# Query and key norm reordered with folded tables, context tiles combined on GpSimd, query panels first

## The edit

The latent tiles 0 and 1 are combined on VectorE as before. For the context tiles 2 and 3 ScalarE now weighs both expert rows and GpSimd does two additions and a multiplication per tile. TensorE runs all four query panels ahead of the transposes of the context tiles, and the keys and the values now lie in two banks each instead of one half of four. Tables of cos and sin times the gain (times the scale, for the queries) are built on VectorE ahead of the split of panel p; the separate multiplication with the gain goes away for the rotated rows, and the rotation multiplies full rows by the two tables. The splits of p+6, p+7 and p+8 on VectorE move behind the keys; on ScalarE p+6 comes after the root of the queries and p+7 and p+8 after the values, which are now copied in one instruction. Two semaphores of another stage are merged into one, in hunks left out here.

```diff
@@ -276,6 +276,7 @@
         window = w(R3 + 3072, 512).rearrange("p (t n) -> p t n", t=2)
         rope_a = w(R3, 1024)
         rope_b = w(R3 + 1024, 1024)
+        rope_cs = w(R1 + 2048, 512).rearrange("p (i t x) -> p i t x", i=4, t=2)
         sq2 = w(R2, 2048)
         s2 = w(R1, 1024).rearrange("p (b n) -> p b n", b=2)
         p2 = w(R1 + 1024, 1024).rearrange("p (b n) -> p b n", b=2)
...
@@ -1160,12 +1161,12 @@
                         mm = product(ps[:, 2 * t, 0:256], hT4(kk, t), at(hi3(slot(p)), slice(None), kk, slice(None)),
                                      kk == 0, kk == KD - 1)
                 mm.then_inc(panel_done, 1)
-                norm_T(10, 1)
                 for q in range(1, 4):
                     rows_product(p + q, hT4, 2, lambda t: ps[:, 2 * t + q // 2, (q % 2) * 256:(q % 2) * 256 + 256])
+                norm_T(10, 1)
                 pe.wait_ge(hT_lo, BANK0[11])
                 for q in range(2):
-                    rows_product(p + 4 + q, hT4, 4, lambda t: ps[:, 4 + t, q * 256:q * 256 + 256])
+                    rows_product(p + 4 + q, hT4, 4, lambda t: ps[:, 4 + 2 * q + t // 2, t % 2 * 256:t % 2 * 256 + 256])
                 pe.wait_ge(qk2_ready, 1)
                 for b in range(4):
@@ -1176,7 +1177,7 @@
                     mm.then_inc(qkt_ready, 1)
                 pe.wait_ge(qk2_ready, 2)
-                pe.wait_ge(v2_ready, 4)
+                pe.wait_ge(v2_ready, 1)
                 for h in range(4):
                     for t in range(4):
                         mm = pe.transpose(ps[:, 4 + h, t * P:(t + 1) * P],
...
@@ -1625,11 +1626,16 @@
                                   y_dram.rearrange("(r c) n -> r (c n)", c=4)[t * P:(t + 1) * P, :]).then_inc(yg_landed[t], 16)
                 def weigh_first(t):
                     act.wait_ge(yg_landed[t], 16 * (m + 1))
-                    y1 = yg[t][:, 0, :]
+                    y1, y2 = yg[t][:, 0, :], yg[t][:, 1, :]
+                    if t >= 2:
+                        act.activation(y2, y2, ACT.Copy, scale=gates[:, 1, t:t + 1])
                     act.activation(y1, y1, ACT.Copy, scale=gates[:, 0, t:t + 1]).then_inc(y1_ready, 1)
                 def square_combined(t):
-                    act.wait_ge(combined, t + 1)
+                    if t < 2:
+                        act.wait_ge(combined, t + 1)
+                    else:
+                        act.wait_ge(context_combined, t - 1)
                     return square(10, xres[:, t, :], 0, D, t)
                 if m == 0:
@@ -1645,6 +1651,7 @@
                     weigh_first(3)
                     evict(10, 0)
                     split(G0["odd"] + 1)
+                    split(G0["odd"] + 2)
                     square_combined(2)
                     square_combined(3).then_inc(sums_ready, 1)
                     root(STEP[10, 1], 2, 2)
@@ -1653,27 +1660,25 @@
                 p = G0["odd"]
                 act.wait_ge(x_ready, 10)
                 spread_rows(1, 2, g_rows, (0,), gate_landed)
+                split(p + 3)
                 evict(10, 1)
-                split(p + 2)
                 act.wait_ge(row_ready, TILE0[11])
                 load(w(R3 + 3072, 512), consts("window"), dftl_landed)
-                split(p + 3)
                 split(p + 4)
                 split(p + 5)
                 act.wait_ge(panel_done, p + 4)
                 act.activation(sq2, psf[:, 0:4 * BANK], ACT.Square).then_inc(sq_ready, 1)
-                split(p + 6)
-                split(p + 7)
                 act.wait_ge(qks_ready, 5)
                 act.activation(std[:, 0:32], ss[:, 0:32], ACT.Sqrt, bias=eps[:, 0:1], scale=1 / HD).then_inc(qkstd_ready, 1)
-                act.wait_ge(panel_done, p + 6)
-                act.activation(sq2[:, 0:1024].rearrange("p (t n) -> p t n", t=4), ps[:, 4:8, 0:256],
-                               ACT.Square).then_inc(sq_ready, 1)
-                for t in range(4):
-                    act.copy(v2[:, t, :], ps[:, 4 + t, 256:512]).then_inc(v2_ready, 1)
-                split(p + 8)
+                split(p + 6)
+                act.wait_ge(panel_done, p + 5)
+                act.activation(sq2[:, 0:1024], psf[:, 4 * BANK:6 * BANK], ACT.Square).then_inc(sq_ready, 1)
                 act.wait_ge(qks_ready, 6)
                 act.activation(std[:, 0:16], ss[:, 0:16], ACT.Sqrt, bias=eps[:, 0:1], scale=1 / HD).then_inc(qkstd_ready, 1)
+                act.wait_ge(panel_done, p + 6)
+                act.copy(w(R3 + 2048, 1024), psf[:, 6 * BANK:8 * BANK]).then_inc(v2_ready, 1)
+                split(p + 7)
+                split(p + 8)
                 for b in range(4):
                     t, j = divmod(b, 2)
                     act.wait_ge(qkt_ready, 4 + b + 1)
...
@@ -2396,6 +2401,15 @@
                     dve.wait_ge(modb_landed, MODB[2])
                     dve.scalar_tensor_tensor(scale_cols[:, :, :], scale_cols[:, :, :], 1.0,
                                              gain_cols[:, 7, :].unsqueeze(1).to_broadcast([P, 2, KD]), ALU.add, ALU.mult)
+                    for i, (g, scale) in enumerate(((rows2[:, 0:HD], HD ** -0.5), (rows2[:, HD:2 * HD], 1.0))):
+                        gh = g.rearrange("p (a h n) -> p a h n", a=2, h=2)
+                        for j, f in enumerate(("cos", "sin")):
+                            for t in range(2):
+                                turn_t = rope_cs[:, 2 * i + j, t, :].rearrange("p (a h n) -> p a h n", a=2, h=2)
+                                angles = k(f)[:, t * 32:(t + 1) * 32].rearrange("p (a n) -> p a n", a=2)
+                                for half in range(2):
+                                    dve.scalar_tensor_tensor(turn_t[:, :, half, :], angles, scale, gh[:, :, half, :],
+                                                             ALU.mult, ALU.mult)
                     dve.drain()
                     split(G0["odd"])
@@ -2422,40 +2436,30 @@
                 combine(1)
                 if m == 0:
                     stats(0)
-                    combine(2)
                     hT_rest(10, 0)
                     split(G0["odd"] + 1)
-                    combine(3)
+                    split(G0["odd"] + 2)
                     stats(1)
                 dve.drain().then_inc(x_ready, 1)
-            def rope(rows, nh, t):
-
-                v = rows.rearrange("p (h x) -> p h x", h=nh)
-                cos = k("cos")[:, t * 32:(t + 1) * 32].rearrange("p (a n) -> p a n", a=2)
-                sin = k("sin")[:, t * 32:(t + 1) * 32].rearrange("p (a n) -> p a n", a=2)
-                A4 = rope_a.rearrange("p (c a h n) -> p c a h n", c=2, a=2, h=16)
-                B4 = rope_b.rearrange("p (c a h n) -> p c a h n", c=2, a=2, h=16)
-                for a in range(2):
-                    c = cos[:, a, :].unsqueeze(1).to_broadcast([P, nh, 16])
-                    s = sin[:, a, :].unsqueeze(1).to_broadcast([P, nh, 16])
-                    x1, x2 = v[:, :, 32 * a:32 * a + 16], v[:, :, 32 * a + 16:32 * a + 32]
-                    dve.tensor_tensor(A4[:, 0, a, 0:nh, :], x1, c, ALU.mult)
-                    dve.tensor_tensor(A4[:, 1, a, 0:nh, :], x2, s, ALU.mult)
-                    dve.tensor_tensor(B4[:, 0, a, 0:nh, :], x1, s, ALU.mult)
-                    dve.tensor_tensor(B4[:, 1, a, 0:nh, :], x2, c, ALU.mult)
-                dve.drain()
-                for a in range(2):
-                    x1, x2 = v[:, :, 32 * a:32 * a + 16], v[:, :, 32 * a + 16:32 * a + 32]
-                    dve.tensor_tensor(x1, A4[:, 0, a, 0:nh, :], A4[:, 1, a, 0:nh, :], ALU.subtract)
-                    dve.tensor_tensor(x2, B4[:, 0, a, 0:nh, :], B4[:, 1, a, 0:nh, :], ALU.add)
+            def rope(x, turned, cos, sin):
+
+                shape = [P, x.shape[1], HD]
+                n = x.shape[1] * HD
+                xc, xs = (v[:, 0:n].rearrange("p (h x) -> p h x", x=HD) for v in (rope_a, rope_b))
+                half = lambda v, i: v.rearrange("p h (a i n) -> p h a i n", a=2, i=2)[:, :, :, i, :]
+                dve.tensor_tensor(xc, x, cos.unsqueeze(1).to_broadcast(shape), ALU.mult)
+                dve.tensor_tensor(xs, x, sin.unsqueeze(1).to_broadcast(shape), ALU.mult)
+                dve.drain()
+                dve.tensor_tensor(half(turned, 0), half(xc, 0), half(xs, 1), ALU.subtract)
+                dve.tensor_tensor(half(turned, 1), half(xc, 1), half(xs, 0), ALU.add)
                 dve.drain()
             def odd():
                 p = G0["odd"]
+                split(p + 3)
                 hT_rest(10, 1)
-                split(p + 2)
-                for x in (3, 4, 5, 6, 7):
+                for x in (4, 5):
                     split(p + x)
                 dve.wait_ge(sq_ready, 5)
@@ -2465,33 +2469,29 @@
                 q3 = w(R0, 2048).rearrange("p (h n) -> p h n", n=HD)
                 dve.tensor_tensor(q3, psf[:, 0:2048].rearrange("p (h n) -> p h n", n=HD), spread(rs[:, 0:32], [P, 32, HD]), ALU.mult)
                 dve.drain()
```

(57 more changed lines are left out.)

## What the kernel has to compute

```python
# after the first mixture of experts (4 tiles of 128 rows: 2 latent, 2 context)
x = x + gate * (y_first * g1 + y_second * g2)          # "combine"
h = modulate(rms_norm(x), shift, scale)                # shift and scale per stream
# attention: 16 query heads, 4 key/value heads of 64; queries for latent rows only
ql = apply_axial_rope(rms_norm_2(hl @ w_qkv[:, :1024], q_g), cos, sin) * 64 ** -0.5
kl = apply_axial_rope(rms_norm_2(hl @ w_k, k_g), cos, sin); vl = hl @ w_v
kc = rms_norm_2(hc @ w_k, k_g);                             vc = hc @ w_v
p  = softmax([ql kl' + window mask, ql kc', sink])          # 16 heads x 2 query tiles
y  = (p_loc @ vl + p_ctx @ vc) @ w_o
def apply_axial_rope(x, cos, sin):   # pairs x1, x2 of 16 values, two axes
    return [x1 * cos - x2 * sin, x1 * sin + x2 * cos]
```

## The kernel as it stood

| | |
|---|---|
| time, median of 3 (lowest, highest) | 2698.47 us (2697.34, 2700.31) |
| profiled execution: its time, its span | 2696.59 us, 2694.7 us |
| mean granted TensorE clock | 0.923 |
| PE busy | 2296.3 us (85%) |
| DVE busy | 1057.0 us (39%) |
| ACT busy | 717.5 us (27%) |
| POOL busy | 195.0 us (7%) |
| DMA | 686.93 MB, mean 255 GB/s |
| chain that ended last | PE 52%, DMA 21%, issue 12%, DVE 8%, ACT 2% |

### One profiled run, no edit

One profiled execution on the slowest core, in us unless ns is written; L12 is line 12 of the kernel. 1 busy time (PEld: TensorE's weight loads), 2 busy tenths in 40 slices (PEclk: granted clock), 3 DMA queues, 4 the chain that ended last, 5 costly groups with the idle time before them and its releaser, 6 DMA issues.

```text
span 2694.7 us, 35690 instructions
## 1 busy us (share of the span) xinstructions
PE 2296.3 (85%) x13982; PEld 1607.6 (60%) x13982; DVE 1057.0 (39%) x1643; ACT 717.5 (27%) x968; POOL 195.0 (7%) x339
## 2 busy tenths in 40 slices
PE   8999689989999589999849888888469869888885
PEld 7888478889888488887843333333365633333332
DVE  5555545555555455563551100110567531100111
ACT  4334433333344333342111001000335311001000
POOL 1001000000001000000001111111000001111110
PEclk9999789999999699999959999999788979999998
DMA  9775128747755067742269999999530279999996
GB/s 337 255 235 170 52 88 284 255 156 250 258 181 174 11 225 257 243 136 96 60 235 386 403 407 409 407 408 412 196 112 1 76 307 398 409 412 410 416 415 259
DMA packets 243209, 686.93 MB, mean 255 GB/s; under 512 B 29530, under 2 KB 168810, under 8 KB 188944
## 3 DMA queue, kind: packets, MB, share of 16 engines
q1 hardware_dynamic: 213584, 642.82, 64.0%
q10 hardware_dynamic: 15856, 22.24, 2.5%
q0 software_dynamic: 13648, 20.16, 2.4%
HBM read 682.70 MB, written 21.07 MB: 261 GB/s over the span
## 4 chain that ended last, share of the span: by engine, by line
PE 52%; DMA 21%; issue 12%; DVE 8%; ACT 2%; DVEq 2%; POOLq 1%; ACTq 1%; POOL 1%; SPq 0%
DMA expert_ahead<-in_w 15%; PE ps L692 13%; PE ps L693 13%; PE ps L694 13%; PE ps L1042 5%; DMA expert_rows<-work,row_of_slot_col 2%; DMA raw<-in_w 2%; PE ps L706 2%; PE ps L733 2%; DVE w_lo L1729 1%; PE ps L1060 1%; DMA router_rows<-work 1%; PE ps L1192 1%; PE ps L1207 1%; ACT w_hi L1249 1%
## 5 line engine op out<-in xcount | busy, mean ns | idle before, releaser
L1729 DVE TENSOR_TENSOR w_lo<-raw,w_hi 128x2048 fp32r<-128x2048 f32 x180 | 411.5, 2290 | 413.3 <-ACT w_hi L1249 413.1
L1249 ACT CAST w_hi<-raw 128x2048 fp32r<-128x2048 f32 x180 | 342.4, 1905 | 443.9 <-PE ps L694 421.3
L692 PE MATMUL ps<-t_hi,w_hi 128*128 128x256 f32 (+1 forms) x1568 | 455.6, 291 | 4.7 <-DVE w_lo L1729 4.6
L693 PE MATMUL ps<-t_lo,w_hi 128*128 128x256 f32 (+1 forms) x1568 | 453.7, 289 | 0.0
L694 PE MATMUL ps<-t_hi,w_lo 128*128 128x256 f32 (+1 forms) x1568 | 451.1, 288 | 0.0
L2368 DVE COPY work<-ps 128x512 f32<-128x512 f32 x64 | 44.3, 692 | 825.0 <-PE ps L1060 825.0
L692 PE MATMUL ps<-w_hi,t_hi 128*128 128x256 f32 (+1 forms) x1088 | 350.9, 322 | 16.5 <-DVE t_lo L1729 12.2
L693 PE MATMUL ps<-w_lo,t_hi 128*128 128x256 f32 (+1 forms) x1088 | 351.5, 323 | 0.0
L694 PE MATMUL ps<-w_hi,t_lo 128*128 128x256 f32 (+1 forms) x1088 | 351.4, 323 | 0.0
L1042 PE MATMUL ps<-raw,work 128*64 128x512 f32 x512 | 254.0, 647 | 68.9 <-DMA raw<-in_w 56.4
L692 PEld LDWEIGHTS ps<-t_hi,w_hi 128*128 128x128 f32 x1568 | 296.4, 189 | 24.5 <-issue 13.5
(11 more groups left out here) (340 smaller groups left out, 2485.7 us busy)
## 6 DMA issues: line engine op xcount, KB each, us to landing
expert_ahead<-in_w SPq DMA_DIRECT2D x188, 1024.0 KB, 27.1
raw<-in_w SPq DMA_DIRECT2D x128, 1024.0 KB
work<-in_w SPq DMA_DIRECT2D x60, 1024.0 KB, 27.3
work<-in_w_mod SPq DMA_DIRECT2D x32, 1536.0 KB, 6.5
raw<-in_ffn_w_gate SPq DMA_DIRECT2D x44, 1024.0 KB, 8.8
raw<-in_ffn_w_up SPq DMA_DIRECT2D x44, 1024.0 KB, 9.8
raw<-in_ffn_w_down SPq DMA_DIRECT2D x44, 1024.0 KB, 5.0
raw<-in_w_in SPq DMA_DIRECT2D x18, 1024.0 KB, 5.3
```

The costliest lines, as they stand in the source:

```text
L692: pe.matmul(dst, a[0], b[0], start=start, stop=False)
L693: pe.matmul(dst, a[0], b[1], start=False, stop=False)
L1249: act.copy(slot(j)[0], src).then_inc(w_hi_ready, 1)
L1729: return dve.tensor_tensor(dst, src, hi.bitcast(F32), ALU.subtract)
```

## A guess before measuring

The prediction took VectorE to set the end, its query reduction queued behind a waiting split. Earlier queries and a shorter key chain bring the first score 18 us earlier: 2698.5 - 18 = 2680.5 us, range 2674 to 2690.

## Timing with the edit

The kernel needs nearly the same time, 0.42% less.

The changed kernel takes 2686.2 us (median of 5 runs, 2684.01 to 2687.57) against 2697.8 us (median of 5) for the kernel before: 11.6 us less, ratio 0.9958 with a 95% interval of 0.9946 to 0.9970. The forecast was 18 us less.

A forecast was written before the change was run, and what follows sets the result against it.

The forecast's parts named there:

- the reduction of the query squares: On VectorE, behind a split waiting for a key/value panel: would start near 1971 instead of 1986.21, 15 us earlier.
- the GpSimd tiles have some 15 us of slack: Context tiles combined on GpSimd: claimed to have some 15 us to spare, with no cost charged.
- its unlikely way to a slower kernel: GpSimd passes slow VectorE beside them, context transposes 20 us late, TensorE at lower clock: about 2702; chance of slower 0.03.
- the new panel order: TensorE finishes the query panels before transposing the context tiles: their end near 1957, 13 us earlier.
- The gain multiplication of the queries: On VectorE after the query reduction: 2.29 us goes, rotation about equal, query done near 1986 against 2004.
- the key chain: Key work on VectorE after the queries: waits for nothing, needs 11.5 us instead of 13.5, done about 1997.5.
- about 2005: First score work on VectorE, after transposes, copies and three splits: about 2005 against 2023.4, 18 us earlier.
- near 1992: End of the two key/value panels on TensorE (192 matmuls, 22.5 us): near 1992, roughly as before.
- This should reach the end whole: From first score to kernel end: the 18 us carry through, as the second mixture's expert weight stream moves along.

## Afterwards

### Why the kernel became 11.6 us faster and not 18

**The main cause is that three splits moved back in the queues of VectorE and ScalarE.** The forecast said that the reduction of the query squares stood behind a split which waits for a key/value panel (it ran at 1986.21 though the squares had begun at 1970.58), and that this order bound the stage. That was right: with nothing but the splits of the first three output panels (p+6 to p+8) moved behind the keys, the kernel before went from 2697.47 to 2686.31 us, and the changed kernel takes 2686.2. The stretch from the low half of the first query panel, p, to the first score fell from 111.29 to 100.51 us. That the whole change gives no more than this one part of it is because its other parts cancel: the tables and the new order gained some us, and the work given to GpSimd lost them again.

**The step that missed: "the GpSimd tiles have some 15 us of slack".** The forecast gave the two context tiles to GpSimd at no cost, because their rows are needed late. They are: the six passes were over at 1936.38, and ScalarE first read the rows at 1942.39 without having waited for them.

```profile
1942.39 1.06 ACT L1261 ACTIVATE work<-x_rows 128x1024 f32<-128x1024 f32 x1
```

But the forecast charged nothing for what the passes do to VectorE meanwhile. The small instructions that turn the sums of squares into row scales took 0.94, 1.94, 2.18 and (a pair) 2.75 us instead of 0.17, 0.16, 0.17 and 0.60, each held until a GpSimd pass of 2.34 to 2.73 us ended. The first transposes began at 1931.71 us. With the context tiles back on VectorE, which then does 7.5 us more work there, they began at 1925.59, the first score came 7.47 us sooner after the low half of panel p, the expert stream 6.51 us sooner, and the kernel took 2679.34 us, 6.9 us less. So the missing term is some 7 us. Its size is surer in the traces than in the times: the five runs spread over 10 us, the intervals of the ratios to the kernel before (0.9931 to 0.9958 and 0.9946 to 0.9970) overlap, and 2.9 us of the difference between the two profiled executions lie behind the start of the expert stream, where nothing was changed. That the passes and not the data make the delay is shown apart from that: with six additions on GpSimd whose result nobody uses put beside that kernel, it took 2690.28 us, some 8 to 11 us more (ratio 0.9964 to 0.9983). The forecast had named this blocking, but only as its unlikely way to a slower kernel, with the context transposes 20 us late, rather than as a term of the sum.

**The forecast leaned on the new panel order, which gave little.** It placed the end of the query panels 13 us earlier, near 1957, and the reduction 15 us earlier in consequence. With the tiles back on VectorE the context transposes, which follow the query panels, began at 1957.46, as forecast. But counted from the low half of panel p the reduction came 14.8 us earlier in that kernel and 13.7 us earlier in the one with nothing but the splits moved, whose panels have the old order: only 1 us of it is the order's. The squares were done at 1967.68, and VectorE was still busy with the context tiles' low halves and two splits until 1970.99.

**The tables and the new order.** The gain multiplication of the queries (2.29 us) goes, and the key chain was put 2 us shorter. In the traces the tables, added to the moved splits, take the stretch from 100.51 to 97.65 us. Most of that is the shorter key chain; the time saved on the queries goes into a longer wait for the squares of the keys, 7.87 instead of 4.00 us. Queries first with the keys' own banks take the stretch on to 93.46 us. The kernel with moved splits and tables took 2681.84 us, and with everything but the GpSimd work 2679.34, beside different runs of the kernel before; their ratios to it, 0.9948 and 0.9945, differ by less than their intervals. So the worth of order and banks, about 3 us by the traces up to the expert stream, isn't shown by the times. Undoing only the tables in the changed kernel gave 2687.55 us, 1.4 us more, which is within the intervals too.

**The first score "about 2005" was met by two errors that cancel.** With the tiles back on VectorE it came at 2005.12. The forecast had VectorE's keys done about 1997.5, and from there transposes, copies and VectorE's three splits. In fact VectorE's keys were done at 1994.47, 3 us sooner, and the rest took 10.65 instead of 7.5 us, on another path. The key/value panels ended at 1994.3 and not "near 1992": TensorE idled 7.82 us ahead of them, and from 1969 to 1972 it ran at a granted clock of 0.50 (1.2 GHz), with a matmul every 0.21 instead of 0.12 us. Then ScalarE copied the values, cast the two splits that the change puts next in its queue (3.70 us), and only then copied the transposed queries and keys, for which TensorE's first score waited 5.11 us. So the kernel keeps on ScalarE the fault that it mends on VectorE. Moving these two splits behind the copies was not tried. That 2679.34 us lies within 1.2 us of the forecast's 2680.5 is in part luck.

**"This should reach the end whole"** was nearly right. In the changed kernel the first score came 11.38 us earlier, the expert stream 10.30, the end of the span 10.6; 1.0 us of the 11.38 stood in the trace before the stretch of the change began. The 1.1 us between first score and stream are given back in the score loop (125.87 against 124.79 us). Over all eight traces the loop took 123.91 us at a granted clock of 0.96 in its early part, 124.79 at 0.84, 125.48 to 125.89 at 0.80 or 0.81, and 126.61 and 126.83 at 0.68. That the clock makes the difference was read from the traces and not tested.

### What to carry to other kernels

Look first at what stands ahead of an instruction in its engine's queue: a piece of work for a later stage that waits for a slower engine costs everything behind it, and moving three such pieces, on two engines, was worth as much here as the whole change. Look at every engine's queue for it, the one behind the new bottleneck too. Work handed to GpSimd beside VectorE isn't free for VectorE, even when the tile has slack: price every SBUF-to-SBUF VectorE instruction of the critical chain at up to one GpSimd pass, above all a chain of tiny ones. Putting the passes later helps only if no such instruction waits there: with GpSimd held back until the row scales were done the kernel took 2688.16 us, no less than the changed kernel, because the subtractions of the low halves were held instead (three pairs took 7.1 us longer).

### What the runs showed of the hardware

- A GpSimd addition or multiplication of 128 x 1024 in fp32 takes 2.34 to 2.41 us undisturbed, against 1.23 us on VectorE. The Trainium skill, "GPSIMD Engine Reference", section "Elementwise — side-by-side cycle accounting", puts the ratio for twice this size at 1.96; 2.35 / 1.23 = 1.9 agrees.
- Held until the end of a GpSimd pass were tensor_tensor, tensor_scalar and scalar_tensor_tensor between SBUF tiles, down to two columns (0.17 us became up to 2.18; a scalar_tensor_tensor of 128 x 1024 took 3.37 instead of 1.28). Not held were a reciprocal (0.17 us inside a pass) and tensor_scalar from PSUM (0.99 us for a pair, as ever).
- It seems to go both ways: a first GpSimd pass that began 0.53 us before the end of a VectorE combining pass took 2.73 us instead of 2.34, and one that began 0.26 us before such an end took 2.46.
- Two held instructions in a row can each meet another pass: a pair of subtractions took 4.07 us instead of 0.76.
- After TensorE had idled 7.82 us in the changed kernel, its granted clock was 0.50 (1.2 GHz) from 1976 to 1979 us, with a matmul every 0.21 us, and 1.00 from 1982 to 1990 us.
